# Expert loop of a mixture-of-experts stage: weights stationary in the up projections, gated activations written transposed

## The chip, the core and the metric
The kernel runs on one core of one Trainium2 chip. The time is device microseconds (us) of that core for one execution of the whole program; lower is better.

## The reference
One inference step of a one-layer decoder trunk in float32, for 1,024 prompt tokens, 16 meta tokens and 64 sample tokens with D_MODEL 1024: a mixer (gated DeltaNet and Mamba-2 heads), a layer norm, a mixture of experts, a second layer norm. The change touches the mixture alone. Each token goes to 2 of 32 experts; the pairs of token and expert are sorted by expert into blocks of 128 slots, and each block is computed with its expert's weights:

```
def block(args):
    tok, e = args
    xb = h[tok]                                   # (128, 1024)
    return (silu(xb @ w1[e]) * (xb @ w3[e])) @ w2[e]
```

w1 and w3 of an expert are 1024 x 512, w2 is 512 x 1024. The results are multiplied by the routing gate and added into the tokens' rows. Everything is float32.

## The kernel before
The program is a row of stages with a barrier between them; in each stage every engine has its own instruction stream, written out by hand, and semaphores tie the streams together. The mixer and the router take the first 1,087 us or so. The expert stage (from line 1797) follows, and a last stage normalises the rows.

The expert stage walks over the used blocks, 32 in this execution: block 0 is written out, blocks 1 to 31 run in a hardware loop on each engine, and a tail ends the last block. The buffers are single: one w1, one w3, one w2, one xg (gathered rows), xgT (the same rows transposed, 8 tiles of 128 x 128, features on the partitions), th, hm, hT (the activations transposed, 4 tiles) and eo.

In one iteration b TensorE does, in this order:
- `up(b, w1, ...)` (line 1893): 8 matmuls into PSUM bank 0, stationary operand one tile of xgT, moving operand a 128 x 512 slice of w1. The result is tokens x 512 features.
- `h_transpose(b - 1)` (line 1900): 4 transposes of hm of the block before into bank 4.
- `up(b, w3, ...)`: the same 8 matmuls with w3 into bank 1.
- `x_transpose(b + 1)` (line 1887): 8 transposes of the next block's rows.
- `down(b - 1)` (line 1909): 8 matmuls of 512 columns, stationary a tile of hT, moving w2, into banks 5 and 6.

Each float32 matmul that is not a transpose stands in the trace as two weight loads and two matmuls; a transpose stands as one of each.

ScalarE computes tanh from bank 0 (`tanh`, line 1944), copies bank 4 to hT (`h_copy`, line 1949), banks 2 and 3 to xgT (`x_copy`, line 1938) and banks 5 and 6 to eo (`out_copy`, line 1956). VectorE writes the index of the next gather (`take`, line 1980), the index and gate of the scatter (`mark`, lines 1992 and 1993), and in `gate` the activation: hm = (th + 1) * bank 0 (line 1985), then hm = hm * bank 1 (line 1988). GpSimd starts the gathers and the scatter-adds by indirect DMA (lines 1862 and 1867), in the order gather, scatter. SyncE loads the weights (line 1829, two DMAs of 1 MB for each of w1, w3, w2): w1 of the next block when this block's first projection is done, w3 of the next block when the second is done, w2 when the down projection of the block before is done.

Of the kernel before, what the change touches and what calls it, by code (L numbers as in the profile page):

```python
# [9 lines left out]
ALU = mybir.AluOpType  # L10
ACT = mybir.ActivationFunctionType
AX = mybir.AxisListType.X

P = 128
D = 1024
KT = D // P
# [16 lines left out]
DE = 512  # L33
# [11 lines left out]


START = dict.fromkeys((
    "e_eo", "e_h3", "e_hT", "e_hT_ps", "e_hm", "e_out", "e_s", "e_xT", "e_xT_ps"), 1)
START.update({"e_eo": 2})


# [57 lines left out]
def program(nc, a):  # L109
    ctx = ExitStack()  # L110
    with ctx:
# [4 lines left out]
        def sem(*names):  # L116
            for n in names:
                sem_names[n] = nc.alloc_semaphore(name=n)
                starts[n] = START.get(n.rstrip("01"), START.get(n, 0))
# [14 lines left out]
        S = sem_names  # L134

        def sb(name, shape, dt=F32):
            return ctx.enter_context(nc.sbuf_tensor("sb_" + name, shape, dt))
# [4 lines left out]
        ident = sb("ident", [P, P])  # L142
# [31 lines left out]
        bank = [ctx.enter_context(nc.psum_tensor(f"bank{i}", [P, 512], F32)) for i in range(8)]  # L174
# [1628 lines left out]
        xgT = A(P, KT, P)  # L1803
        th = A(P, DE)
        hm = A(P, DE)
        hT = A(P, DE // P, P)
# [1 line left out]
        idx = sb("idx", [P, 1], I32)  # L1808
        oidx = sb("oidx", [P, 1], I32)
        ogate = A(P, 1)  # L1810
        sem("w1_in", "w3_in", "w2_in", "e_idx", "e_x", "e_xT_ps", "e_xT", "e_h1", "e_h3", "e_th", "e_s", "e_hm", "e_hT_ps", "e_hT", "e_out", "e_eo", "e_og", "e_st", "e_go")

        begin()
        with nc.Block() as block:
            def last_block(e):
                return e.value_load(table[0:1, 0:1], min_val=E - 1, max_val=NBMAX - 1)
# [62 lines left out]
            @block.tensor  # L1879
            def _(e):  # L1880
                last = last_block(e)

                def x_transpose(b):
                    e.wait_ge(S["e_x"], 16 * (b + 1))
                    e.wait_ge(S["e_xT"], b + 1)
                    for k in range(KT):
                        mm = e.transpose(bank[2 + k // 4][:, (k % 4) * P:(k % 4 + 1) * P], xg[:, k * P:(k + 1) * P], ident[:])  # L1887
                    mm.then_inc(S["e_xT_ps"], 1)

                def up(b, w, bk, done, arrived):  # L1890
                    e.wait_ge(S[arrived], 32 * (b + 1))
                    for k in range(KT):
                        mm = e.matmul(bank[bk][:], xgT[:, k, :], w[:, k, :], start=(k == 0), stop=(k == KT - 1))  # L1893
                    mm.then_inc(S[done], 1)

                def h_transpose(b):
                    e.wait_ge(S["e_hm"], b + 2)
                    e.wait_ge(S["e_hT"], b + 1)
                    for k in range(DE // P):
                        mm = e.transpose(bank[4][:, k * P:(k + 1) * P], hm[:, k * P:(k + 1) * P], ident[:])  # L1900
                    mm.then_inc(S["e_hT_ps"], 1)

                def down(b):
                    e.wait_ge(S["w2_in"], 32 * (b + 1))
                    e.wait_ge(S["e_hT"], b + 2)
                    e.wait_ge(S["e_eo"], b + 2)
                    for s in range(2):
                        for k in range(DE // P):
                            mm = e.matmul(bank[5 + s][:], hT[:, k, :], w2[:, k, s * 512:(s + 1) * 512], start=(k == 0), stop=(k == DE // P - 1))  # L1909
                    mm.then_inc(S["e_out"], 1)  # L1910

                x_transpose(0)
                e.wait_ge(S["e_xT"], 2)
                up(0, w1, 0, "e_h1", "w1_in")
                up(0, w3, 1, "e_h3", "w3_in")
                x_transpose(1)
                with e.Fori(1, last + 1) as b:
                    b1 = e.snap(b + 1)
                    e.wait_ge(S["e_xT"], b1 + 1)
                    e.wait_ge(S["e_hm"], b + 1)  # L1920
                    up(b, w1, 0, "e_h1", "w1_in")
                    h_transpose(b - 1)
                    up(b, w3, 1, "e_h3", "w3_in")
                    x_transpose(b1)
                    down(b - 1)
                h_transpose(last)
                down(last)
                e.wait_ge(S["e_st"], 16 * (last + 1) + 16)

            @block.scalar  # L1930
            def _(e):
                last = last_block(e)

                def x_copy(b):
                    e.wait_ge(S["e_xT_ps"], b + 2)
                    e.wait_ge(S["e_h3"], b + 1)
                    for s in range(2):
                        copy = e.activation(xgT[:, 4 * s:4 * s + 4, :].rearrange("p k n -> p (k n)"), bank[2 + s][:], ACT.Copy)  # L1938
                    copy.then_inc(S["e_xT"], 1)

                def tanh(b):
                    e.wait_ge(S["e_h1"], b + 1)
                    e.wait_ge(S["e_s"], b + 1)
                    e.activation(th, bank[0][:], ACT.Tanh, scale=0.5).then_inc(S["e_th"], 1)  # L1944

                def h_copy(b):
                    e.wait_ge(S["e_hT_ps"], b + 2)
                    e.wait_ge(S["e_out"], b + 1)
                    e.activation(hT.rearrange("p k n -> p (k n)"), bank[4][:], ACT.Copy).then_inc(S["e_hT"], 1)

                def out_copy(b):
                    e.wait_ge(S["e_out"], b + 2)
                    e.wait_ge(S["e_og"], b + 1)
                    e.wait_ge(S["e_st"], 16 * b + 16)
                    for s in range(2):
                        copy = e.activation(eo[:, s * 512:(s + 1) * 512], bank[5 + s][:], ACT.Copy, scale=ogate[:, 0:1])  # L1956
                    copy.then_inc(S["e_eo"], 1)

                x_copy(0)
                tanh(0)  # L1960
                x_copy(1)
                with e.Fori(1, last + 1) as b:
                    b1 = e.snap(b + 1)
                    bm = e.snap(b - 1)
                    tanh(b)
                    h_copy(bm)
                    x_copy(b1)
                    out_copy(bm)
                h_copy(last)
                out_copy(last)  # L1970

            @block.vector
            def _(e):
                last = last_block(e)

                def take(b):

                    e.wait_ge(S["e_x"], 16 * b)
                    e.wait_ge(S["e_xT_ps"], b + 1)
                    e.tensor_scalar(idx[:], slot[:, bass.ds(b, 1)], 1.0, None, ALU.mult).then_inc(S["e_idx"], 1)  # L1980

                def gate(b):
                    e.wait_ge(S["e_th"], b + 1)
                    e.wait_ge(S["e_hT_ps"], b + 1)
                    e.scalar_tensor_tensor(hm, th, 1.0, bank[0][:], ALU.add, ALU.mult).then_inc(S["e_s"], 1)
                    e.wait_ge(S["e_s"], b + 2)
                    e.wait_ge(S["e_h3"], b + 2)
                    e.tensor_tensor(hm, hm, bank[1][:], ALU.mult).then_inc(S["e_hm"], 1)

                def mark(b):  # L1990
                    e.wait_ge(S["e_st"], 16 * b + 16)
                    e.tensor_scalar(oidx[:], slot[:, bass.ds(b, 1)], 1.0, None, ALU.mult)  # L1992
                    e.tensor_scalar(ogate, sgate[:, bass.ds(b, 1)], 1.0, None, ALU.mult).then_inc(S["e_og"], 1)

                e.memset(eo, 0.0).then_inc(S["e_go"], 1)
                take(0)
                take(1)
                gate(0)
                with e.Fori(1, last + 1) as b:
                    take(b + 1)  # L2000
                    mark(b - 1)
                    gate(b)
                mark(last)
# [159 lines left out]
```

## Time and profile before
| what | us |
|---|---|
| median of 3 runs (lowest, highest) | 1882.32 (1882.25, 1883.04) |
| the profiled execution | 1882.96 |
| its span in the trace | 1881.2 |
| TensorE busy in the span (share) | 1669.7 (89%) |
| VectorE, ScalarE, GpSimd busy | 536.6, 393.2, 300.0 |
| line 1893, up projections: busy, instructions | 451.5, 1024 |
| line 1909, down projections: busy, instructions | 227.9, 512 |
| line 1900, transposes of the activations: busy, instructions | 19.2, 128 |

The span is what the trace covers; the execution's own time is 1.8 us more. PE in a row is TensorE's matmuls, PEld its weight loads (they can overlap matmuls), DVE VectorE, ACT ScalarE, POOL GpSimd, SPq the queue of SyncE. A duration of one matmul in the trace is its latency; in a row of several back to back, the distance from its start to the start of the next row divided by the count is what one of them costs.

### The profile page before, as it was taken

What the parts mean: (1) busy time and instruction counts of PE and PEld (TensorE: products, weight loads), DVE (VectorE), ACT (ScalarE), POOL (GpSimd) and SP (SyncE); (2) the same over time, 40 slices, a digit from 0 to 9 for tenths busy, and PEclk for the clock granted to TensorE, in tenths of its full rate; (3) what the DMA queues carried; (4) which work ended last, traced back from release to release, by engine and by line L of the source; (5) the groups of instructions that cost most, each with busy time, mean ns of one, the idle gap of its engine ahead of it and who ended that gap; (6) DMA issues with size and microseconds to landing.
All of it is one profiled execution on the core that took longest, in us unless ns stands there. A gap on an engine that the chain in (4) does not pass through costs nothing. (4 is left out here: it accounts for less than half of the span.)

```text
span 1881.2 us, 18060 instructions
## 1 busy us (share of the span) xinstructions
PE 1669.7 (89%) x6288; PEld 1015.7 (54%) x6288; DVE 536.6 (29%) x1113; ACT 393.2 (21%) x979; POOL 300.0 (16%) x244
## 2 busy tenths in 40 slices
PE   8999999996778999999997269999999999999950
PEld 7666666664655677777774134444444444444420
DVE  1344444201335444444452500000000000000008
ACT  1211111111212344444430001111111111111112
POOL 0000000000314343333340001111111111111105
PEclk8999999998557999999997579999999999999975
DMA  6143222312322122222100169999999999999935
GB/s 227 43 116 110 71 71 71 93 59 78 111 90 78 64 72 86 91 90 90 73 35 23 59 220 337 330 340 339 339 327 339 332 330 339 339 339 326 340 103 190
DMA packets 173764, 334.21 MB, mean 178 GB/s; under 512 B 37560, under 2 KB 67176, under 8 KB 172424
## 3 DMA queue, kind: packets, MB, share of 16 engines
q1 hardware_dynamic: 163048, 294.30, 44.9%
q0 software_dynamic: 9504, 34.61, 7.0%
q10 hardware_dynamic: 1152, 4.52, 0.6%
q8 instruction: 36, 0.59, 0.1%
q14 instruction: 24, 0.20, 0.0%
HBM read 281.33 MB, written 52.07 MB: 177 GB/s over the span
## 5 line engine op out<-in xcount | busy, mean ns | idle before, releaser
L1893 PE MATMUL bank<-sb_arena 128*128 128x512 f32 x1024 | 451.5, 594 | 3.6 <-ACT sb_arena L1938 2.5
L358 PE MATMUL bank<-sb_arena 128*128 128x368 f32 x1344 | 421.1, 476 | 6.6 <-DMA sb_arena<-xT 6.6
L358 PEld LDWEIGHTS bank<-sb_arena 128*128 128x128 f32 x1344 | 257.4, 192 | 168.2 <-DMA sb_arena<-w_conv 6.6
L1893 PEld LDWEIGHTS bank<-sb_arena 128*128 128x128 f32 x1024 | 192.5, 191 | 234.5 <-issue 229.9
L1909 PE MATMUL bank<-sb_arena 128*128 128x512 f32 x512 | 227.9, 598 | 8.1 <-DMA sb_arena<-w 8.1
L1992 DVE TENSOR_SCALAR sb_oidx<-sb_slot 128x1 int32 x32 | 4.9, 154 | 548.0 <-DMA d_acc<-sb_arena,sb_oidx 547.9
L1909 PEld LDWEIGHTS bank<-sb_arena 128*128 128x128 f32 x512 | 95.8, 192 | 117.2 <-issue 108.9
L1867 POOL DMA_INDIRECT d_acc<-sb_arena,sb_oidx x32 | 51.0, 1592 | 613.3 <-ACT sb_arena L1956 613.3
L829 PE MATMUL bank<-sb_arena 128*128 128x512 f32 (+1 forms) x288 | 134.2, 607 | 5.8 <-DVE sb_rlog L1384 5.0
L1938 ACT ACTIVATE sb_arena<-bank 128x512 f32<-128x512 f32 x66 | 35.8, 594 | 276.6 <-PE bank L1887 276.6
L1335 DVE TENSOR_TENSOR sb_arena<-sb_arena,bank 128x256 f32<-128x256 f32 (+1 forms) x102 | 41.4, 413 | 159.5 <-PE bank L752 103.1
L1562 POOL TENSOR_TENSOR sb_arena<-sb_arena 128x512 f32<-128x512 f32 (+1 forms) x9 | 11.0, 1225 | 475.5 <-ACT sb_arena L1011 475.5
L829 PEld LDWEIGHTS bank<-sb_arena 128*128 128x128 f32 (+1 forms) x288 | 50.9, 188 | 60.3 <-issue 58.7
L1956 ACT ACTIVATE sb_arena<-bank,sb_arena 128x512 f32<-128x512 f32 x64 | 40.5, 684 | 196.6 <-PE bank L1909 196.6
L419 DVE SCALAR_TENSOR_TENSOR sb_arena<-sb_arena 128x1040 f32<-128x1040 f32 x60 | 78.1, 1302 | 2.1
L1529 POOL TENSOR_TENSOR sb_arena<-sb_arena,sb_mask 128x512 f32<-128x512 f32 x48 | 73.2, 1531 | 14.1 <-DVE sb_arena L1254 4.8
L732 PE MATMUL bank<-sb_arena 128*128 128x128 f32 (+1 forms) x408 | 59.9, 296 | 17.4 <-DVE sb_arena L1335 15.8
L732 PEld LDWEIGHTS bank<-sb_arena 128*128 128x128 f32 (+1 forms) x408 | 55.6, 207 | 28.0 <-issue 24.7
L1066 ACT ACTIVATE sb_arena<-bank 128x256 f32<-128x256 f32 (+1 forms) x102 | 38.7, 380 | 124.2 <-PE bank L732 121.5
L1944 ACT ACTIVATE sb_arena<-bank 128x512 f32<-128x512 f32 x32 | 19.1, 597 | 181.1 <-PE bank L1893 181.1
L415 DVE TENSOR_SCALAR sb_arena<-sb_arena 128x1040 f32<-128x1040 f32 x20 | 16.5, 823 | 135.0 <-ACT sb_arena L296 135.0
L752 PE MATMUL bank<-sb_arena 128*128 128x128 f32 (+1 forms) x336 | 49.1, 294 | 2.5 <-ACT sb_arena L1072 1.3
(315 smaller groups left out, 1711.8 us busy)
## 6 DMA issues: line engine op xcount, KB each, us to landing
sb_arena<-w SPq DMA_DIRECT2D x192, 1024.0 KB, 7.9
sb_arena<-w_conv SPq DMA_DIRECT2D x28, 512.0 KB, 4.7
d_conv<-sb_arena SPq DMA_DIRECT2D x28, 512.0 KB, 3.2
sb_arena<-d_conv SPq DMA_DIRECT2D x8, 1792.0 KB, 7.4
sb_arena<-d_gam SPq DMA_DIRECT2D x8, 768.0 KB, 4.0
d_x<-sb_arena SPq DMA_DIRECT2D x9, 512.0 KB, 2.6
sb_arena<-xT ACTq DMA_DIRECT2D x8, 552.0 KB, 9.5
sb_arena<-w_out SPq DMA_DIRECT2D x8, 512.0 KB, 4.8
```

Of the source, the lines that this page charges most:

```text
L358: last = e.matmul(bank[3 * r + s][:, 0:TN], wring[n % NV][:, k, :], xT[:, k, TN * s:TN * s + TN], start=(k == 0), stop=(k == KT - 1))
L419: e.scalar_tensor_tensor(aP, raw[r][:, i:i + TP], convw[:, n, i:i + 1], aP, ALU.mult, ALU.add)
L732: last = e.matmul(bY[0:n, q * P:q * P + n], bt[level % 2][0:n, h0 + q, 0:n], X[0:n, h0 + q, 0:n], start=True, stop=True)
L752: last = e.matmul(bZ[0:n, q * P:q * P + n], XT[0:n, h0 + q, 0:n], ys[0:n, h0 + q, 0:n], start=True, stop=True)
L829: last = e.matmul((D0, D1)[half][0:m, :], mixT[:, k, 0:m], wo[:, k, half * 512:(half + 1) * 512], start=(k == 0), stop=(k == KT - 1))
L1066: e.activation(ys[0:n, h0:h0 + 2, 0:n], heads(bY)[0:n, 0:2, 0:n], ACT.Copy).then_inc(S[f"lv_ys{s}"], 1)
L1335: e.tensor_tensor(d, d, heads(bZ)[0:n, 0:2, 0:n], ALU.subtract).then_inc(S[f"lv_x{s}"], 1)
L1529: e.tensor_tensor(bt[level % 2][0:n, :, 0:n], at[0:n, :, 0:n], bc1(mk(i)[0:n, LV + level, 0:n], n, GH, n), ALU.mult).then_inc(S["lv_bt"], 1)
L1867: e.indirect_dma_start(a["d_acc"], bass.IndirectOffsetOnAxis(ap=oidx[:, 0:1], axis=0), eo, None, compute_op=ALU.add).then_inc(S["e_st"], 16)
L1893: mm = e.matmul(bank[bk][:], xgT[:, k, :], w[:, k, :], start=(k == 0), stop=(k == KT - 1))
L1909: mm = e.matmul(bank[5 + s][:], hT[:, k, :], w2[:, k, s * 512:(s + 1) * 512], start=(k == 0), stop=(k == DE // P - 1))
L1956: copy = e.activation(eo[:, s * 512:(s + 1) * 512], bank[5 + s][:], ACT.Copy, scale=ogate[:, 0:1])
```

## The change
The up projections swap their operands. Stationary is now a 128 x 128 tile of w1 or w3, moving is a tile of xgT with 128 columns (tokens): 4 output tiles times 8 k-steps, so 32 matmuls of 128 columns where there were 8 of 512. Banks 0 and 1 then hold features x tokens, four tiles side by side, which is already the layout of hT. VectorE's second multiply writes hT directly. `h_transpose` on TensorE and `h_copy` on ScalarE are gone, with their semaphores. The second multiply of block b now also waits for `e_out`, that is for the end of `down(b - 1)`, which reads the old hT; TensorE waits for `e_s` (first multiply) ahead of the w1 projection, and for `e_hT` (second multiply) ahead of the w3 projection.

```diff
                 def up(b, w, bk, done, arrived):
                     e.wait_ge(S[arrived], 32 * (b + 1))
-                    for k in range(KT):
-                        mm = e.matmul(bank[bk][:], xgT[:, k, :], w[:, k, :], start=(k == 0), stop=(k == KT - 1))
+                    for d in range(DE // P):
+                        for k in range(KT):
+                            mm = e.matmul(bank[bk][:, d * P:(d + 1) * P], w[:, k, d * P:(d + 1) * P], xgT[:, k, :], start=(k == 0), stop=(k == KT - 1))
                     mm.then_inc(S[done], 1)
-
-                def h_transpose(b):
-                    e.wait_ge(S["e_hm"], b + 2)
-                    e.wait_ge(S["e_hT"], b + 1)
-                    for k in range(DE // P):
-                        mm = e.transpose(bank[4][:, k * P:(k + 1) * P], hm[:, k * P:(k + 1) * P], ident[:])
-                    mm.then_inc(S["e_hT_ps"], 1)
...
                 with e.Fori(1, last + 1) as b:
                     b1 = e.snap(b + 1)
                     e.wait_ge(S["e_xT"], b1 + 1)
-                    e.wait_ge(S["e_hm"], b + 1)
+                    e.wait_ge(S["e_s"], b + 1)
                     up(b, w1, 0, "e_h1", "w1_in")
-                    h_transpose(b - 1)
+                    e.wait_ge(S["e_hT"], b + 1)
                     up(b, w3, 1, "e_h3", "w3_in")
                     x_transpose(b1)
                     down(b - 1)
-                h_transpose(last)
                 down(last)
...
-                def h_copy(b):
-                    e.wait_ge(S["e_hT_ps"], b + 2)
-                    e.wait_ge(S["e_out"], b + 1)
-                    e.activation(hT.rearrange("p k n -> p (k n)"), bank[4][:], ACT.Copy).then_inc(S["e_hT"], 1)
...
                 def gate(b):
                     e.wait_ge(S["e_th"], b + 1)
-                    e.wait_ge(S["e_hT_ps"], b + 1)
+                    e.wait_ge(S["e_hT"], b + 1)
                     e.scalar_tensor_tensor(hm, th, 1.0, bank[0][:], ALU.add, ALU.mult).then_inc(S["e_s"], 1)
                     e.wait_ge(S["e_s"], b + 2)
                     e.wait_ge(S["e_h3"], b + 2)
-                    e.tensor_tensor(hm, hm, bank[1][:], ALU.mult).then_inc(S["e_hm"], 1)
+                    e.wait_ge(S["e_out"], b + 1)
+                    e.tensor_tensor(hT.rearrange("p k n -> p (k n)"), hm, bank[1][:], ALU.mult).then_inc(S["e_hT"], 1)
```

On TensorE, from the start of the body of the expert loop to the down projection, in the kernel before (a count counts matmuls; sb_ident marks the transposes):

```order
L1920 REGISTER_ALU
L1891 REGISTER_ALU
L1893 MATMUL bank<-sb_arena 128x512 x8
L1900 MATMUL bank<-sb_ident,sb_arena 128x128 x4
L1893 MATMUL bank<-sb_arena 128x512 x8
L1884 REGISTER_ALU
L1887 MATMUL bank<-sb_ident,sb_arena 128x128 x8
L1904 REGISTER_ALU
L1909 MATMUL bank<-sb_arena 128x512 x8
```

And the same stretch in the changed kernel, whose up projections are line 1894 and whose down projection is line 1903:

```order
L1914 REGISTER_ALU
L1891 REGISTER_ALU
L1894 MATMUL bank<-sb_arena 128x128 x64
L1884 REGISTER_ALU
L1887 MATMUL bank<-sb_ident,sb_arena 128x128 x8
L1898 REGISTER_ALU
L1903 MATMUL bank<-sb_arena 128x512 x8
```

The two up projections now follow each other with nothing between, with four times the matmuls of a quarter of the columns each; the four transposes between them are gone, the eight of the next block's rows and the down projection stand where they stood.

On VectorE, the loop body up to the second multiply, with the semaphores waited for, in the kernel before (a semaphore is printed under the name that its number had first; h_gam is `e_h3`, h_rc `e_s`, and p_later here `e_hT_ps`):

```order
L1979 REGISTER_ALU [waits h_cp]
L1980 ISA [waits h_v]
L1980 TENSOR_SCALAR sb_idx<-sb_slot 128x1
L1991 ISA
L1992 ISA [waits p_sig]
L1992 TENSOR_SCALAR sb_oidx<-sb_slot 128x1
L1993 REGISTER_ALU
L1993 TENSOR_SCALAR sb_arena<-sb_sgate 128x1
L1985 SCALAR_TENSOR_TENSOR sb_arena<-sb_arena,bank 128x512 [waits p_later,h_rows]
L1988 TENSOR_TENSOR sb_arena<-sb_arena,bank 128x512 [waits h_gam,h_rc]
```

And in the changed kernel, which allocates two semaphores fewer, so that numbers shift (p_later is now `e_out` and q_rows `e_hT`):

```order
L1965 REGISTER_ALU [waits h_cp]
L1966 ISA [waits h_v]
L1966 TENSOR_SCALAR sb_idx<-sb_slot 128x1
L1978 ISA
L1979 ISA [waits p_past]
L1979 TENSOR_SCALAR sb_oidx<-sb_slot 128x1
L1980 REGISTER_ALU
L1980 TENSOR_SCALAR sb_arena<-sb_sgate 128x1
L1971 SCALAR_TENSOR_TENSOR sb_arena<-sb_arena,bank 128x512 [waits q_rows,h_rows]
L1975 TENSOR_TENSOR sb_arena<-sb_arena,bank 128x512 [waits p_later,h_gam,h_rc]
```

The second multiply has gained one wait, for the end of the down projection of the block before; what is behind it on VectorE, the `take` of the next iteration first, now stands behind that wait.

## Rows read from the trace of the kernel before
**Rows 1.** Busy time by stretch: expert loop, then two stretches of the mixer.
```profile
core 0: us, PE busy (x) PEld busy (x) DVE busy (x) ACT busy (x) POOL busy (x), PEclk, DMA share, GB/s
1140.00:1750.00 610.00, 610.00 (x1667) 287.37 (x1666) 48.02 (x138) 95.56 (x167) 71.88 (x56) 1.00 0.98 334
614.70:615.69 0.99, 0.99 (x9) 0.99 (x9) 0.00 (x0) 0.24 (x1) 0.00 (x0) 1.00 0.75 319
684.00:690.30 6.30, 6.30 (x59) 6.30 (x58) 4.86 (x14) 2.23 (x10) 3.75 (x4) 1.00 0.00 0
```

**Rows 2.** Timeline, one iteration: start, duration (us), engine, line, operation [idle before].
```profile
1321.22 7.03 PE L1893 MATMUL bank<-sb_arena 128*128 128x512 f32 x16
...
1325.47 0.97 POOL L1862 DMA_INDIRECT sb_arena<-d_x,sb_idx  x1 [0.30 <-issue]
...
1328.09 0.60 PE L1900 MATMUL bank<-sb_ident,sb_arena 128*128 128x128 f32 x4
...
1328.53 7.03 PE L1893 MATMUL bank<-sb_arena 128*128 128x512 f32 x16
...
1335.39 1.04 PE L1887 MATMUL bank<-sb_ident,sb_arena 128*128 128x128 f32 x8
...
1335.66 0.69 DVE L1988 TENSOR_TENSOR sb_arena<-sb_arena,bank 128x512 f32<-128x512 f32 x1 [2.27 <-PE bank L1893]
...
1336.27 7.03 PE L1909 MATMUL bank<-sb_arena 128*128 128x512 f32 x16
```

**Rows 3.** Timeline of TensorE, iteration 31 and the tail.
```profile
1781.44 7.03 PE L1893 MATMUL bank<-sb_arena 128*128 128x512 f32 x16
...
1812.06 9.92 PE L1909 MATMUL bank<-sb_arena 128*128 128x512 f32 x16 [8.11 <-DMA sb_arena<-w]
```

**Rows 4.** Waits of the DMA queue of SyncE, 1200 to 1700 us: total, times, longest.
```profile
SPq L1829 <- PE bank L1909: 156.3, 23, 6.8
```

**Rows 5.** Timeline of the weight loads, 684 to 690 us: first start, time, count.
```profile
683.89 0.97 PEld L651 LDWEIGHTS bank<-sb_arena 128*128 128x128 f32 x8
...
686.57 0.47 PEld L660 LDWEIGHTS bank<-sb_ident,sb_arena 128*128 128x128 f32 x4
...
687.45 0.97 PEld L668 LDWEIGHTS bank<-sb_ones,sb_arena 128*128 128x128 f32 x8
...
688.34 0.30 PEld L707 LDWEIGHTS bank<-sb_arena 128*128 128x128 f32 x2
```

**Rows 6.** The same view at 615 us.
```profile
614.70 0.97 PEld L732 LDWEIGHTS bank<-sb_arena 128*128 128x128 f32 x8 [0.81 <-POOL sb_arena L1529]
615.58 0.47 PEld L737 LDWEIGHTS bank<-sb_ident,sb_arena 128*128 128x128 f32 x4
```

**Rows 7.** Timeline of the matmuls, 684 to 688 us.
```profile
684.00 1.06 PE L651 MATMUL bank<-sb_arena 128*128 128x128 f32 x8
...
686.67 0.60 PE L660 MATMUL bank<-sb_ident,sb_arena 128*128 128x128 f32 x4
...
687.11 0.61 PE L666 MATMUL bank<-sb_arena 128*128 128x128 f32 x4
...
687.56 0.95 PE L668 MATMUL bank<-sb_ones,sb_arena 128*128 128x1 f32 x8
```

**Rows 8.** Timeline of TensorE where the expert stage begins.
```profile
1131.19 7.13 PE L1893 MATMUL bank<-sb_arena 128*128 128x512 f32 x16 [1.12 <-DMA sb_arena<-w]
```

**Rows 9.** DMA queues over the whole span, and small transfers: count, KB, us to landing.
```profile
q8 instruction: 36, 0.59, 0.1%
...
o_pconv<-sb_arena SPq DMA_DIRECT2D x20, 1.5 KB, 1.4
```

**Rows 10.** DMA queues from 1140 to 1400 us.
```profile
q1 hardware_dynamic: 31065, 73.91, 79.3%
q0 software_dynamic: 3456, 12.58, 18.4%
q14 instruction: 1, 0.01, 0.0%
```

More of the change, by code:

```diff
@@ L47 @@
 START = dict.fromkeys((
-    "e_eo", "e_h3", "e_hT", "e_hT_ps", "e_hm", "e_out", "e_s", "e_xT", "e_xT_ps"), 1)
+    "e_eo", "e_h3", "e_hT", "e_out", "e_s", "e_xT", "e_xT_ps"), 1)
 START.update({"e_eo": 2})
@@ L1810, in program @@
         ogate = A(P, 1)
-        sem("w1_in", "w3_in", "w2_in", "e_idx", "e_x", "e_xT_ps", "e_xT", "e_h1", "e_h3", "e_th", "e_s", "e_hm", "e_hT_ps", "e_hT", "e_out", "e_eo", "e_og", "e_st", "e_go")
+        sem("w1_in", "w3_in", "w2_in", "e_idx", "e_x", "e_xT_ps", "e_xT", "e_h1", "e_h3", "e_th", "e_s", "e_hT", "e_out", "e_eo", "e_og", "e_st", "e_go")
         begin()
@@ L1965, in _ @@
                     tanh(b)
-                    h_copy(bm)
                     x_copy(b1)
                     out_copy(bm)
-                h_copy(last)
                 out_copy(last)
```

## The prediction
> **What bounds the kernel now.** First the busy time by stretch: from 1140 to 1750 us, inside the expert loop, TensorE is busy for all 610.00 of 610.00 us at a granted clock of 1.00 (2.4 GHz), while VectorE, ScalarE and GpSimd have 48, 96 and 72 us of work [rows 1]. The DMA engines show a share of 0.98 there, so they could be a bound too; the waits of SyncE's queue answer that: ahead of the w2 loads the queue waited 156.3 us for the down projection in 23 iterations, some 6.8 us in each [rows 4]. The loads wait for TensorE, not the reverse. Then the timeline of one iteration [rows 2]: w1 projection from 1321.22, transposes of the activations from 1328.09, w3 projection from 1328.53, transposes of the next rows from 1335.39, down projection from 1336.27. None of these rows has an idle time before it. Iteration 31 starts at 1781.44 [rows 3], 21 iterations after the one at 1321.22, so an iteration is 460.22 / 21 = 21.915 us. That is TensorE's work and nothing else: what the change does to this sum it does to the kernel, 31 times.
>
> **What goes.** Four transposes per iteration: 1328.53 - 1328.09 = 0.44 us [rows 2]. ScalarE's copy to hT goes as well, but TensorE waits for ScalarE nowhere in this loop, so it counts nothing.
>
> **What is added.** Each projection streams the same number of columns as before (8 x 512 = 32 x 128), but the trace has two passes per float32 matmul, so a projection goes from 16 passes with 16 weight loads to 64 passes with 64 weight loads. Before, a projection takes 6.87 and 6.86 us [rows 2], 0.429 us a pass; a quarter of that would be 0.1073 us. The question is the price p of one pass of 128 columns with its own weight load, back to back at a clock of 1.00. The mixer has such passes. Between 684.00 and 686.67 stand three rows of 8, 24 passes in 2.67 us, 0.1113 us each [rows 7]. Their loads start at 683.89 and the first behind them at 686.57, 24 loads in 2.68 us, 0.1117 us each [rows 5]. The eight passes of line 668 move one column only, and still their loads take 0.89 us, 687.45 to 688.34, 0.1113 us each [rows 5]. So it is the weight load that sets the pace there, not the columns. The clock of that stretch is 1.00 [rows 1]. Four passes of line 666 take 0.45 us, 0.1125 each [rows 7], and this is the dear end. Eight loads at 614.70 take 0.88 us up to 615.58, 0.110 each [rows 6], and the transposes of the loop the same (0.44 / 4); this is the cheap end. The times are given to 0.01 us, so rows of 24 tell p better than rows of 4 or 8: I take 0.1117.
>
> The mixer's stretch has no DMA traffic beside it, the expert loop has 334 GB/s [rows 1]. The eight loads at 614.70 ran at a DMA share of 0.75 and 319 GB/s [rows 1, 6] and were not slower, so I add nothing for it.
>
> The Trainium skill (TensorE: Matmul & The Clock Gate, section The mechanism) says that a weight load overlaps matmuls in flight only when it is for another group of rows; all loads here take all 128 rows, so by that rule load and product would follow each other. The trace disagrees: 24 pairs of both in 2.67 us [rows 7] leave no room for it, and the sum stays with p; what the rule would make of it is the last rival below.
>
> **The sum.** An iteration changes by 128 p - 13.73 - 0.44 us; with p = 0.1117 that is 14.30 - 14.17 = +0.13 us, and for iterations 2 to 31 it is 30 x 0.128 = +3.8 us. Block 0 has two projections and no transposes in front of the loop: 2 x (7.149 - 6.865) = +0.57 us. In iteration 1 the w3 projection starts only when w3 lands, 1.12 us after TensorE was ready [rows 8]; the load was released by the w3 projection of block 0. What happens between is hidden in that wait, the transposes as well as the longer w1 projection; the longer w3 projection counts, +0.28 us. In the tail TensorE waits 8.11 us for w2, until 1812.06 [rows 3]; this load is released by the down projection of block 30, and the last four transposes lie inside the wait, so their going earns nothing. Together +4.7 us; in general 4032 p - 445.7 us. At 0.110 it is -2.2 us, at 0.1125 it is +7.9 us. No change comes out at p = 0.1105.
>
> The profiled execution took 1882.96 us, 1.8 us more than its span; with the change 1887.7. It was 0.6 us above the median of 1882.32, so as a median I predict 1887.0 us. What can be told from no change is about 0.2%, 3.8 us; the sum passes that at p = 0.1115.
>
> **The added wait.** The second multiply of block b now starts after the down projection of block b - 1, at the end of the iteration. Before, it started 0.27 us after TensorE's release and took 0.69 us [rows 2], so hT is ready about 1 us into the next iteration. TensorE asks for it first ahead of the w3 projection, 7.1 us in, since that overwrites bank 1; slack 6 us. Queued behind it on VectorE is the index for the next gather. The gather at 1325.47 started 4.25 us into its iteration [rows 2], since GpSimd does the scatter first; the index will be there some 3 us earlier than that, so the gather doesn't move. The index and gate of the scatter follow still later and waited for a scatter to land before. I count the added wait at nothing. If that cover were gone, the gather would be late by what the index is late, and TensorE would wait for its rows. The first multiply now waits for the second multiply of the block before, which is earlier in the same queue: nothing.
>
> **Rivals.**
> Columns set the price, not loads (the other side). If the load's cadence of 0.1113 to 0.1117 us in the mixer comes from something those stretches have and the loop has not (short groups, changing sources), a pass costs what its columns cost, 0.1073 us, a quarter of a 512-column pass. Then 4032 x 0.1073 - 445.7 = -13.1 us, 1869 us. It decides once p is below 0.1096, where the gain passes 3.8 us. For it: the cheap rows at 0.110. Against it: a one-column pass still costs 0.1113 [rows 5].
>
> The weight stream becomes the bound. At a share of 0.98 of 21.915 us the DMA engines need 21.5 us an iteration. TensorE now reads w1 and w3 as stationary tiles and the tokens four times over; if that slowed the transfers by 5%, an iteration would be 22.5 us, +0.6 us, 30 times +18 us, 1900 us. It decides from about 2.5%. For it: the share. Against it: SyncE's wait of 6.8 us per iteration [rows 4], and that I see no transfer slowed by TensorE.
>
> Instruction fetch. The loop body on TensorE grows from 60 to 152 pairs of load and matmul. The page counts 36 fetches of instructions on queue 8, 0.59 MB [rows 9], and between 1140 and 1400 us, in a dozen iterations, that queue has no row at all [rows 10]: the body is held on the chip. If the longer body isn't, each of 31 iterations stalls for at least a small transfer, 1.4 us [rows 9], +43 us, 1926 us. The body, at 16.4 KB a fetch, would be some 1.2 fetches long instead of 0.5.
> The Trainium skill (Runtime: NRT & Kernel Launch, section Instruction fetch mechanics) says that a taken branch to a target outside the held window forces such a fetch, and gives TensorE a larger store than the other engines; the trace agrees so far that a short loop fetches nothing, and no row shows a long one.
>
> Load and product in series, the rule named above: a pass would cost a load and its columns, 0.1113 + 0.1073 = 0.2186 us, and 4032 x 0.2186 - 445.7 = +436 us, 2318 us. Rows 7 speak against it.
>
> **Chances.** The forecast with p between 0.110 and 0.1125, 1880.1 to 1890.2 us: 74%, of which 30 lie within 0.2% and 44 above. Columns set the price: 11%. The weight stream: 5%. Instruction fetch: 6%. In series: 1%. Some wait I have overlooked: 3%. So faster by over 0.2% 11%, within it 30%, slower 59%. The range reaches a little beyond the forecast's own, toward both kinds of rival: 1879 to 1893 us.
>
> **What the changed profile would show.** Right: TensorE still at 610 of 610 us in the loop, projections of 7.1 to 7.2 us one behind the other, an iteration of 22.04 us, weight loads of the projections 0.11 us apart with no idle time between, the second multiply starting just after the down projection ends, and the same 8 us wait for w2 in the tail. Wrong: projections of 6.9 us (columns), or of 7.3 us and more; an idle time ahead of a projection with a DMA as releaser (stream, or a late gather); or rows of queue 8 inside the loop (fetch).

## The result and the profile after

The changed kernel took 1885.76 us in the median against 1882.28 us for the kernel before, 18 runs each; the ratio is 1.0020 with a 95% interval of 1.0012 to 1.0028, so it is slower by 2.3 to 5.3 us. Predicted were 1887.0 us, +4.7 us.

The busy time of the expert loop after, the same stretch as the first of [rows 1] (columns as there):

```profile
core 0: us, PE busy (x) PEld busy (x) DVE busy (x) ACT busy (x) POOL busy (x), PEclk, DMA share, GB/s
1140.00:1750.00 610.00, 610.00 (x4198) 503.06 (x4197) 45.43 (x137) 82.39 (x140) 71.80 (x56) 1.00 0.98 332
```

TensorE is still busy for all of it, at a granted clock of 1.00. Its weight loads went from 287 to 503 us, ScalarE lost its copy (96 to 82 us), and the weight stream moves 332 instead of 334 GB/s, a little slower since the iterations are a little longer.

The timeline of one iteration after, beside [rows 2] (start, duration in us, engine, line, operation, idle time before it):

```profile
1322.75 14.45 PE L1894 MATMUL bank<-sb_arena 128*128 128x128 f32 x128
...
1323.05 0.69 DVE L1975 TENSOR_TENSOR sb_arena<-sb_arena,bank 128x512 f32<-128x512 f32 x1 [10.13 <-PE bank L1903]
...
1323.66 0.15 DVE L1966 TENSOR_SCALAR sb_idx<-sb_slot 128x1 int32 x1
...
1326.99 0.97 POOL L1862 DMA_INDIRECT sb_arena<-d_x,sb_idx  x1 [0.30 <-issue]
...
1337.04 1.04 PE L1887 MATMUL bank<-sb_ident,sb_arena 128*128 128x128 f32 x8
1337.92 7.03 PE L1903 MATMUL bank<-sb_arena 128*128 128x512 f32 x16
```

128 passes in 1337.04 - 1322.75 = 14.29 us, 0.1116 us each. The second multiply starts 0.30 us after the down projection has ended, the gather 4.24 us after it (4.25 before), and the gather's index is written 3.33 us ahead of the gather. The tail of the timeline of TensorE, beside [rows 3]:

```profile
1785.45 14.46 PE L1894 MATMUL bank<-sb_arena 128*128 128x128 f32 x128
...
1800.62 7.03 PE L1903 MATMUL bank<-sb_arena 128*128 128x512 f32 x16
1816.79 9.17 PE L1903 MATMUL bank<-sb_arena 128*128 128x512 f32 x16 [9.15 <-DMA sb_arena<-w]
```

Iteration 31 starts 462.70 us after iteration 10: 22.033 us an iteration, where it was 21.915. The start of the stage, beside [rows 8]:

```profile
1104.55 15.99 PE L1894 MATMUL bank<-sb_arena 128*128 128x128 f32 x128 [1.18 <-ACT sb_arena L1931]
1120.38 1.04 PE L1887 MATMUL bank<-sb_ident,sb_arena 128*128 128x128 f32 x8
...
1131.52 7.38 PE L1894 MATMUL bank<-sb_arena 128*128 128x128 f32 x64 [1.35 <-DMA sb_arena<-w]
...
1146.49 14.45 PE L1894 MATMUL bank<-sb_arena 128*128 128x128 f32 x128
```

and the same places in the kernel before, with the end of its loop (the last row begins where the down projection of block 30 ends):

```profile
1104.87 15.41 PE L1893 MATMUL bank<-sb_arena 128*128 128x512 f32 x32 [1.18 <-ACT sb_arena L1938]
1120.11 1.04 PE L1887 MATMUL bank<-sb_ident,sb_arena 128*128 128x128 f32 x8
...
1145.90 7.03 PE L1893 MATMUL bank<-sb_arena 128*128 128x512 f32 x16
...
1803.35 0.60 PE L1900 MATMUL bank<-sb_ident,sb_arena 128*128 128x128 f32 x4
```

The two projections of block 0 take 15.83 us, where they took 15.24.

### The profile page after: what moved, and what is told of

It reads as the page before. It is cut to its first block and busy times, and to the rows that moved or that the text cites. A ratio compares the mean times of both kernels' runs of the same rounds, so it can differ in the third digit from the quotient of the medians.

```text
span 1885.5 us, 23881 instructions
## 1 busy us (share of the span) xinstructions
PE 1672.7 (89%) x9232; PEld 1268.0 (67%) x9232; DVE 533.6 (28%) x1113; ACT 377.1 (20%) x947; POOL 299.7 (16%) x244
## 5 line engine op out<-in xcount | busy, mean ns | idle before, releaser
L1894 PEld LDWEIGHTS bank<-sb_arena 128*128 128x128 f32 x4096 | 463.7, 192 | 19.0 <-issue 17.4
L1894 PE MATMUL bank<-sb_arena 128*128 128x128 f32 x4096 | 464.4, 276 | 3.9 <-ACT sb_arena L1931 2.5
L358 PEld LDWEIGHTS bank<-sb_arena 128*128 128x128 f32 x1344 | 257.5, 192 | 168.0 <-DMA sb_arena<-w_conv 6.4
L1903 PE MATMUL bank<-sb_arena 128*128 128x512 f32 x512 | 227.2, 597 | 9.1 <-DMA sb_arena<-w 9.1
L1903 PEld LDWEIGHTS bank<-sb_arena 128*128 128x128 f32 x512 | 95.6, 192 | 118.3 <-issue 118.3
L1975 DVE TENSOR_TENSOR sb_arena<-sb_arena,bank 128x512 f32<-128x512 f32 x32 | 22.0, 687 | 324.4 <-PE bank L1903 318.6
L732 PE MATMUL bank<-sb_arena 128*128 128x128 f32 (+1 forms) x408 | 59.9, 296 | 17.4 <-DVE sb_arena L1335 15.8
```

The lines of the kernel that those rows point to most:

```text
L358: last = e.matmul(bank[3 * r + s][:, 0:TN], wring[n % NV][:, k, :], xT[:, k, TN * s:TN * s + TN], start=(k == 0), stop=(k == KT - 1))
L732: last = e.matmul(bY[0:n, q * P:q * P + n], bt[level % 2][0:n, h0 + q, 0:n], X[0:n, h0 + q, 0:n], start=True, stop=True)
L1894: mm = e.matmul(bank[bk][:, d * P:(d + 1) * P], w[:, k, d * P:(d + 1) * P], xgT[:, k, :], start=(k == 0), stop=(k == KT - 1))
```

## The experiments

My theory was that the pace of a 128-column pass is set by its own weight load, 0.1116 us, a little more than what 128 columns cost. The rivals: each pass carries a fixed extra of its own, whatever its columns; the issue of two instructions per pass sets the pace; the DMA transfers beside it do; and, apart from the passes, the added wait costs something.

**Half the columns.** The edit in `up`:

```diff
-mm = e.matmul(bank[bk][:, d * P:(d + 1) * P], w[:, k, d * P:(d + 1) * P], xgT[:, k, :], ...)
+mm = e.matmul(bank[bk][:, d * P:d * P + 64], w[:, k, d * P:(d + 1) * P], xgT[:, k, 0:64], ...)
```

> The changed kernel, but each matmul of the up projections moves 64 columns (the first 64 tokens of the block) instead of 128; the other half of banks 0 and 1 keeps what it held, so the output is not the reference's. Same 64 weight loads per projection. If the weight load sets the pace of a pass (my theory), or the issue of two instructions does, a projection stays at 64 x 0.1116 = 7.15 us and the iteration at 22.03 us. If a pass costs its columns plus a fixed extra (0.1067 + 0.005), a projection falls to about 64 x 0.058 = 3.7 us and TensorE begins to wait for weights.

The timeline of this kernel:

```profile
1319.75 14.40 PE L1894 MATMUL bank<-sb_arena 128*128 128x64 f32 x128
1333.99 1.04 PE L1887 MATMUL bank<-sb_ident,sb_arena 128*128 128x128 f32 x8
```

128 passes in 14.24 us against 14.29: half of the columns are worth 0.05 us. Under a full load, a pass does not cost its columns plus an extra. The whole took 1905.10 us in its one run, slower than the changed kernel, which I had not expected; the start of the stage shows why:

```profile
1098.90 27.57 PE L1894 MATMUL bank<-sb_arena 128*128 128x64 f32 x128 [1.17 <-ACT sb_arena L1931]
...
1129.53 27.56 PE L1894 MATMUL bank<-sb_arena 128*128 128x64 f32 x128 [1.36 <-ACT sb_arena L1931]
...
1158.59 7.41 PE L1903 MATMUL bank<-sb_arena 128*128 128x512 f32 x16
```

and the busy time by stretch, with the granted clock as the number before the DMA share:

```profile
1100.00:1120.00 20.00, 20.00 (x96) 20.00 (x96) 0.69 (x1) 0.60 (x1) 0.00 (x0) 0.50 0.43 149
1140.00:1150.00 10.00, 10.00 (x49) 10.00 (x49) 0.69 (x1) 0.60 (x1) 0.00 (x0) 0.50 0.58 185
1160.00:1170.00 10.00, 10.00 (x52) 6.65 (x52) 0.79 (x2) 1.27 (x3) 1.63 (x1) 1.00 0.66 242
```

In blocks 0 and 1 the clock stayed at 0.50 (1.2 GHz) although TensorE was never idle within the 27 us of passes, and rose to 1.00 (2.4 GHz) only with the first down projection. At 0.50 a pass took 0.214 us. From the first pass of the stage to iteration 2 it was 66.94 us (1098.90 to 1165.84), where the changed kernel took 41.94 (1104.55 to 1146.49).

**Half the load.** The stationary tile is `w[:, k, d * P:d * P + 64]`, the output `bank[bk][0:64, ...]`.

> The changed kernel, but the stationary tile has 64 columns instead of 128 (half of the output features are not computed; output not the reference's). 128 columns move as before. If the weight load sets the pace, a pass now costs only its columns, 0.107 to 0.109 us, a projection 6.9 to 7.0 us, the iteration about 21.6 us. If the issue of instructions or an extra per pass sets it, the projection stays at 7.15 us and the iteration at 22.03 us.

The same view of this kernel:

```profile
1319.76 14.19 PE L1894 MATMUL bank<-sb_arena 128*64 128x128 f32 x128
1333.88 1.09 PE L1887 MATMUL bank<-sb_ident,sb_arena 128*128 128x128 f32 x8
```

128 passes took 14.12 us, 0.1103 each, less than with full loads but not the 13.8 to 14.0 I had expected. The iteration was 22.010 us (21 of them in 462.21 us, up to the start at 1781.97), not 21.6; some 0.15 us of it are lost where stationary tiles of another width follow: from the start of the next rows' transposes to the next iteration (1341.77) it is 7.89 us, where the changed kernel takes 7.74. So this run points to the load, but by less than half of a small difference; it does not exclude the issue of instructions. The 128 passes of the changed kernel take 0.56 us more than the two projections before (14.29 against 13.73). Half the load gives back 0.17 us of that, and 0.39 us stay.

**Both halved.** The two edits together.

> The changed kernel with both sides halved: stationary tiles of 64 columns and 64 moving columns (a quarter of the products; output not the reference's), still 64 passes with 64 loads per projection. Halving the columns alone left 128 passes at 14.24 us, halving the load alone at 14.12 us, each against 14.29; both leave it open whether the load or the issue of two instructions per pass holds the pace near 0.11 us. If it is the load, both halved give a pass of about 0.056 to 0.065 us at a granted clock of 1.00 and 128 passes in 7 to 8.5 us, with TensorE then waiting for weights. If it is the issue of instructions, 128 passes stay at 14 us.

The timeline of one iteration, with GpSimd's scatter (line 1867) and gather (line 1862):

```profile
1161.93 7.68 PE L1894 MATMUL bank<-sb_arena 128*64 128x64 f32 x128
...
1164.19 1.60 POOL L1867 DMA_INDIRECT d_acc<-sb_arena,sb_oidx  x1 [21.98 <-ACT sb_arena L1944]
...
1166.10 0.97 POOL L1862 DMA_INDIRECT sb_arena<-d_x,sb_idx  x1 [0.30 <-issue]
...
1175.68 1.97 PE L1887 MATMUL bank<-sb_ident,sb_arena 128*128 128x128 f32 x8 [6.07 <-DMA sb_arena<-d_x,sb_idx]
```

The 128 passes were over in about 7.7 us, 0.06 us each, with the same number of instructions. The issue of instructions is not what holds a pass at 0.11 us. With halved columns alone it stayed at 0.111, and with both it fell to half: the load of 128 columns is what costs 0.111 us, 128 moving columns cost nearly as much (0.1103 us with half the load), and the dearer of the two counts.

This run also shows what comes next when TensorE has less to do. It waited about 6 us in nearly every iteration for the gathered rows, and the clock fell to 0.50 in that wait: in the iteration above it was 1.00 up to 1174.00, some 4 us after the last pass, and 0.50 when the rows had come. The whole took 1932.59 us in its one run. From the end of the down projection (1161.93) to the arrival of the rows (1175.68) it is 13.75 us: ScalarE's copy, the scatter, the gather behind it, 9.58 us from its start to TensorE's.

**Half as many loads.** 256 moving columns per stationary tile.

```diff
-for d in range(DE // P):
+for d in range(DE // P // 2):
     for k in range(KT):
-        mm = e.matmul(bank[bk][:, d * P:(d + 1) * P], w[:, k, d * P:(d + 1) * P], xgT[:, k, :], ...)
+        mm = e.matmul(bank[bk][:, 2 * d * P:2 * (d + 1) * P], w[:, k, d * P:(d + 1) * P], xgT[:, k // 2 * 2:k // 2 * 2 + 2, :]..., ...)
```

> The changed kernel, but half as many matmuls with 256 moving columns each (two k-tiles of xgT side by side; sums over the wrong things, output not the reference's): the same columns with half the weight loads, 32 passes per projection. If the load sets the pace only where it is longer than the columns, a pass costs 0.2133 + about 0.002 us, a projection 6.9 us as before the change, the iteration 21.6 us. If each pass carries an extra of 0.005 us whatever its width, 32 x 0.218 = 6.99 us and an iteration of 21.72 us.

The timeline of TensorE:

```profile
1314.86 13.98 PE L1894 MATMUL bank<-sb_arena 128*128 128x256 f32 x64
1328.68 1.04 PE L1887 MATMUL bank<-sb_ident,sb_arena 128*128 128x128 f32 x8
```

64 passes in 13.82 us, 0.2159 each, 6.91 us a projection: with the load covered, the swapped operands cost within 0.05 us what the old order cost. The extra of 0.005 us a pass is out. A smaller one is not: 32 passes more than before cost 0.09 us more, 0.0028 us each. By that figure, an estimate, 128 passes with the load covered would take 14.00 us, which is 0.27 us of the 0.56; the load accounts for 0.17, and 0.12 stay open. The whole took 1868.33 us, 13.65 us under the one run of the kernel before beside it.

**The swap alone.** The changed kernel with four transposes of hT put back between the projections.

> The changed kernel with four transposes of hT into the free bank 4 put back between the two projections (nobody reads them). If the terms of the sum add up, the iteration goes from 22.03 to 22.47 us and the whole by 30 x 0.44 = 13.2 us, to about 1899 us, which shows what the swap of operands costs by itself (+17 us against the kernel before). If the transposes were partly hidden under the projections, the iteration grows by less than 0.44 us.

The timeline of TensorE, two stretches:

```profile
1322.70 7.31 PE L1894 MATMUL bank<-sb_arena 128*128 128x128 f32 x64
1329.85 0.60 PE L1918 MATMUL bank<-sb_ident,sb_arena 128*128 128x128 f32 x4
1330.29 7.31 PE L1894 MATMUL bank<-sb_arena 128*128 128x128 f32 x64
...
1794.57 7.31 PE L1894 MATMUL bank<-sb_arena 128*128 128x128 f32 x64
```

A projection 7.15 us, the transposes 0.44 us, the iteration (1794.57 - 1322.70) / 21 = 22.470 us, 0.437 more than in the changed kernel. The terms add up. The whole took 1896.06 us in its one run, 3 us less than expected; its expert stage began 3.9 us earlier than in the changed kernel's trace (1097.48 against 1101.41).

**The transposes out alone.** The changed kernel with `up` as in the kernel before:

```diff
-for d in range(DE // P):
-    for k in range(KT):
-        mm = e.matmul(bank[bk][:, d * P:(d + 1) * P], w[:, k, d * P:(d + 1) * P], xgT[:, k, :], ...)
+for k in range(KT):
+    mm = e.matmul(bank[bk][:], xgT[:, k, :], w[:, k, :], ...)
```

> The transposes alone taken out: the changed kernel with the up projections of the kernel before (tokens stationary, 8 matmuls of 512 columns); hT then holds the activations untransposed and the output is not the reference's. TensorE's sum is 3 x 6.87 + 0.88 = 21.48 us an iteration against 21.92 before. If nothing else binds, the whole falls by 30 x 0.44 + 0 = 13 us, to about 1869 us, and this is what the change would have brought with projections at the old price. If the weight stream binds first (share 0.98 of 21.9 us = 21.5 us), TensorE starts to wait for weights and part of it is lost.

The timeline of TensorE, two iterations that lie 21 apart:

```profile
1316.31 13.90 PE L1893 MATMUL bank<-sb_arena 128*128 128x512 f32 x32
1330.04 1.04 PE L1887 MATMUL bank<-sb_ident,sb_arena 128*128 128x128 f32 x8
...
1767.30 13.90 PE L1893 MATMUL bank<-sb_arena 128*128 128x512 f32 x32
```

21.476 us an iteration, 1866.62 us in the median, ratio 0.9915 with an interval of 0.9896 to 0.9933. The 0.44 us per iteration are won in full, and the 13 us expected of the whole lie within the interval. The DMA share read 1.00 over the same stretch. TensorE's matmuls waited there only once, for a gather; its weight loads (PEld) waited for a gather 21 times, which the matmul still running hid but for that once. The busy time by stretch and the waits (total, times, longest) show it:

```profile
1140.00:1750.00 610.00, 609.10 (x1587) 281.54 (x1586) 47.12 (x142) 83.79 (x142) 73.40 (x57) 1.00 1.00 341
```

```profile
PE bank L1887 <- DMA sb_arena<-d_x,sb_idx: 0.9, 1, 0.9
PEld bank L1887 <- DMA sb_arena<-d_x,sb_idx: 8.2, 21, 1.7
```

**Fewer transfers.** In the loop w3 is loaded only in a quarter.

> The changed kernel, but in the loop w3 of the next block is loaded only in a quarter (two of eight k-tiles; the others keep the old weights, output not the reference's), so the DMA engines have a quarter less to move. If TensorE's weight loads keep their pace beside the transfers, a projection stays at 7.15 us and the iteration at 22.03 us. If the transfers slow the loads, a projection falls toward 6.98 us (0.109 a pass) and the iteration toward 21.7 us.

Busy time by stretch, and then the timeline of TensorE:

```profile
1140.00:1750.00 610.00, 610.00 (x4228) 505.49 (x4227) 46.35 (x140) 81.44 (x138) 71.80 (x56) 1.00 0.78 261
```

```profile
1318.28 14.46 PE L1895 MATMUL bank<-sb_arena 128*128 128x128 f32 x128
1332.57 1.04 PE L1888 MATMUL bank<-sb_ident,sb_arena 128*128 128x128 f32 x8
```

At 261 instead of 332 GB/s the 128 passes take the same 14.29 us, and the iteration 22.033 us. The transfers do not slow the loads. Its single time of 1881.62 us says nothing against that: its expert stage began at 1095.55 us, 5.9 us earlier than in the changed kernel's trace, for reasons ahead of the stage.

**Without the added wait.** The second multiply writes a buffer nobody reads, and the down projection reads zeros.

```diff
-e.wait_ge(S["e_out"], b + 1)
-e.tensor_tensor(hT.rearrange("p k n -> p (k n)"), hm, bank[1][:], ALU.mult).then_inc(S["e_hT"], 1)
+e.tensor_tensor(hX.rearrange("p k n -> p (k n)"), hm, bank[1][:], ALU.mult).then_inc(S["e_hT"], 1)
```

> The changed kernel, but the second multiply writes a buffer that nobody reads and no longer waits for the down projection; the down projection reads zeros (output not the reference's). If the added wait costs nothing, as I predicted, the iteration stays at 22.03 us. If it cost something through the index of the next gather, the iteration falls.

The timeline of TensorE, two iterations that lie 21 apart:

```profile
1321.46 14.45 PE L1895 MATMUL bank<-sb_arena 128*128 128x128 f32 x128
...
1784.16 14.46 PE L1895 MATMUL bank<-sb_arena 128*128 128x128 f32 x128
```

21 iterations in 462.70 us, 22.033 each, to the hundredth what the changed kernel takes. The added wait costs nothing.

**A version faster than both.** In both kernels TensorE waits in the tail for w2, since the single buffer is free only after the down projection of block 30. The kernel before with a second buffer for the last block:

```diff
+        w2e = A(P, DE // P, D)
...
                 ex = expert(last)
-                e.wait_ge(S["e_out"], last + 1)
-                load(w2, a["w2"], ex, "w2_in")
+                load(w2e, a["w2"], ex, "w2e_in")
```

and the last down projection reads w2e.

> The kernel before, with a second w2 buffer for the last block alone, so that its w2 need not wait for the down projection of block 30. The wait of 8.1 us in the tail should go; the last four transposes and ScalarE's copy, hidden in it before, come out with about 1.5 us; the last down projection runs at full clock, 6.9 us instead of 9.8. Together about -10 us, 1872 us. If the weights land no earlier because the DMA engines are full, less.

The end of TensorE's timeline:

```profile
1792.82 1.09 PE L1887 MATMUL bank<-sb_ident,sb_arena 128*128 128x128 f32 x8 [0.83 <-DMA sb_arena<-d_x,sb_idx]
...
1802.76 7.11 PE L1912 MATMUL bank<-sb_arena 128*128 128x512 f32 x16 [1.55 <-ACT sb_arena L1952]
```

1875.28 us in the median, ratio 0.9962 with an interval of 0.9943 to 0.9981, 3.6 to 10.7 us faster than the kernel before; I had expected 10. From the end of block 30's down projection (1800.61) to the end of the last one it is 9.26 us, where it was 18.63. The wait of 8.1 us is gone, the copy to hT comes out with 1.55 us, the last down projection takes 7.11 us instead of 9.92. In the last iteration, beside the earlier load, a gather landed late and TensorE waited 0.83 us for it.

## Why the prediction held

The numbers of both traces from the first up projection on, step by step:

| step | predicted | measured |
|---|---|---|
| a pass of 128 columns | 0.1117 us | 0.1116 us |
| iterations 2 to 31 | +3.8 us | +3.55 us (30 x 0.118) |
| block 0 | +0.57 us | +0.59 us |
| iteration 1 | +0.28 us | +0.32 us |
| wait for w2 in the tail | no change | +0.59 us |
| added wait | 0 | 0 |
| last down projection | no change | -0.75 us |

Iteration 1 is 1120.38 to 1146.49 after and 1120.11 to 1145.90 before; the starts of iteration 2 come from the timelines of the same executions, as do the ends of block 30's down projection, 1807.49 (1800.62 and the 6.87 us that such a row takes) and 1803.35.

The steps measured add up to +4.30 us, and the spans of the two traces differ by 4.3. The medians of 18 runs differ by 3.48, and the runs of one kernel by some 6 us, so the total says little about steps of a few tenths. What carries the account is the loop, +3.55 us.

What bounds the kernel: right. TensorE's own sum is the iteration, before and after, in all the variants that leave it more than 21.4 us of work.

Block 0: the agreement of 0.57 and 0.59 us is luck. The same 128 passes took 15.75, 15.83, 16.73 and 17.34 us in the four traces that have them unchanged at this place, since the clock is still at 0.50 when they begin and rises at different times. The sum had reckoned them at the full clock.

The price of a pass: right in size, and right that the load sets it. It came from a stretch of another stage with the same shape, and the stretches of 24 told more than those of 4 (0.1125) and 8 (0.110). That the load and not the product sets it was read off the one-column passes of [rows 5]; halving the columns (14.24 us) and then both (7.7 us) shows it. But the load is not all of what the swap costs. The rival put a pass without the load's part at 0.1073 us, a quarter of a pass of 512 columns, and with half the load it is 0.1103. At that price an iteration would come out 0.05 us under the old one (128 x 0.1103 - 14.17), and not 0.44: splitting the columns into more passes accounts for more of the 0.56 us than the load does (0.27 us by the estimate from the 256-column passes, 0.39 at most, against 0.17).

The tail: missed by 0.59 us. I had it unchanged; the load of w2 landed 9.30 us after the end of the down projection of block 30 instead of 8.71. In the run without the added wait it was 8.72 again (1806.20 to 1814.92), and the last down projection took 9.94 there, so I take this as variation from one execution to the next and not as an effect of the change: in the nine traces with this tail and no wait in the iteration ahead of it, the load landed 8.7 to 9.3 us after that end. The last down projection's -0.75 us is of the same kind: it starts after a wait, at a granted clock of 0.50, and how long it runs at that differs (8.49 to 9.94 us among the runs here). The two nearly cancel, which is luck as well.

"The DMA engines need 21.5 us an iteration": no run bears this out or refutes it. I multiplied the share by the iteration, which is 21.48 us. With the transposes out, the iteration was 21.476 us, TensorE's own sum, with the share at 1.00 and nobody waiting for weights. That is not under 21.48. But a share of 1.00 is no full load either, as two stretches of one iteration of that run show:

```profile
1316.00:1321.00 5.00, 5.00 (x13) 2.16 (x12) 0.75 (x2) 1.27 (x2) 2.04 (x2) 1.00 0.86 314
1331.00:1336.00 5.00, 5.00 (x13) 2.20 (x12) 0.00 (x0) 1.08 (x2) 0.00 (x0) 1.00 1.05 387
```

How short an iteration the stream would allow stays open.

The next bound, which I did not name: I gave the index of the gather 3 us of slack and left it there. The index has it, but the gathered rows have less. In [rows 2] the gather starts at 1325.47 and TensorE needs the rows at 1335.39, 9.92 us later. Between 1140 and 1750 us of that trace the gathers landed so long after their start:

```profile
DMA to landing us min/median/max: 8.5/8.6/9.0
```

That is 0.9 to 1.4 us of slack in the kernel before. The change makes projections longer and so widens it a little; a change that makes them faster eats it up. Without the transposes the rows are needed 9.49 us after the gather's start, the gathers there landed after 8.6 to 10.5 us (median 8.9), and the wait of 0.9 us and the 21 waits of the weight loads are the result. With both operands halved it was all gone.

The rivals: that columns set the price fell with the loop's own rows (14.29 us and not 13.73), and so did load and product in series. The rule that I weighed stands in the Trainium skill (TensorE: Matmul & The Clock Gate, section The mechanism), by which a load overlaps matmuls in flight only when it is for another group of rows. The traces disagree: a full-width load and 128 full-width columns fit into 0.1116 us together, where in series they would take about twice that. Instruction fetch did not show: between 1140 and 1400 us the queues of the changed kernel are

```profile
q1 hardware_dynamic: 30845, 73.46, 79.2%
q0 software_dynamic: 3375, 12.32, 18.1%
q14 instruction: 1, 0.01, 0.0%
```

with no row of queue 8, as in [rows 10], though the body has 152 pairs of load and matmul. Queue 8 went from 36 to 38 fetches over the whole program; none of them lies between 1140 and 1750 us, one of the two more lies between 1105 and 1122 us, in block 0, and one behind 1750. The weight stream did not slow either.

## What to carry to other kernels

Before swapping stationary and moving operands, count the weight loads, not only the columns: where a float32 pass moves 128 columns, its load of 128 columns is slightly longer than the product, and each further pass costs a little of its own. A saving of four transposes (0.44 us) is spent on some 4 nanoseconds in each of 128 passes (0.56 us). The price could be read here within half a nanosecond from 24 passes of that shape back to back at the full clock in another stage (0.1113 to 0.1117 us, against 0.1116); single rows of 4 and 8 were off by up to 2 nanoseconds. When a loop is bound by one engine, look up how much the next chain has left, here the gather with about a microsecond, before giving that engine less to do.

## What the runs showed of the hardware that I had not expected

Passes of 64 columns under full loads kept TensorE busy without a gap for 27 us and did not raise the granted clock from 0.50. 128-column passes at the same place ran at 0.50 up to 1107 us, and with both operands halved the clock rose as early, as one stretch of each shows, the changed kernel first:

```profile
1112.00:1120.00 8.00, 8.00 (x74) 8.00 (x73) 0.69 (x1) 0.60 (x1) 0.00 (x0) 1.00 0.67 211
1106.00:1107.00 1.00, 1.00 (x20) 1.00 (x19) 0.00 (x0) 0.00 (x0) 0.00 (x0) 1.00 0.61 238
```

Once raised by the time of the first down projection, the clock stayed at 1.00 through the same 64-column passes for the whole loop. Why it stayed low before is not shown. And a kernel with a quarter of the products in its projections was 49.9 us slower than the kernel before beside it, since each wait for the gathered rows brought the clock down to 0.50 and the transposes and the down projection behind it (mostly 8.5 to 9.2 us instead of 7.0) ran partly at it.
